# Byte-range dependency tracking in place of arena fences, in a hybrid decoder layer

**Profiler page.** One profiled execution on the slowest core, in us unless ns is written; L12 is line 12 of the kernel. 1 busy time (PEld: TensorE's weight loads), 2 busy tenths in 40 slices (PEclk: granted clock), 3 DMA queues, 4 the chain that ended last, 5 costly groups with the idle time before them and its releaser, 6 DMA issues.

```text
span 12572.5 us, 165439 instructions; the slowest of 8 cores (12468.8 to 12572.5 us)
## 1 busy us (share of the span) xinstructions
PE 8957.9 (71%) x56096; PEld 4292.5 (34%) x56096; DVE 4940.2 (39%) x11221; ACT 4057.8 (32%) x6960; POOL 536.0 (4%) x1223
## 2 busy tenths in 40 slices
PE   2656768767667776777767677676876767678688
PEld 1323333333333333333323333333432333333333
DVE  2424443334353343432444443344334444434342
ACT  0303325243132423415223142422522233152441
POOL 0100000000000000000000000000000000000000
PEclk7877879888778888888878798887987878898777
DMA  8471231312213122130222313022031221213112
GB/s 132 86 145 63 86 107 35 109 51 71 106 54 124 46 104 76 59 115 21 101 92 71 109 51 122 35 88 105 31 113 63 102 79 71 106 45 112 55 48 99
DMA packets 158074, 1033.57 MB, mean 82 GB/s; under 512 B 18144, under 2 KB 26336, under 8 KB 51040
## 3 DMA queue, kind: packets, MB, share of 16 engines
q1 hardware_dynamic: 154800, 969.51, 21.7%
q0 software_dynamic: 2448, 53.48, 3.5%
HBM read 1042.84 MB, written 87.03 MB: 90 GB/s over the span
## 4 chain that ended last, share of the span: by engine, by line
PE 64%; DVE 12%; ACT 11%; issue 8%; DMA 2%; another core or an unknown queue 2%; POOL 1%; DVEq 1%; ACTq 0%; POOLq 0%; SPq 0%
PE psum L198 64%; ACT arena L198 11%; DVE arena L198 10%; POOL arena L198 1%; DMA wring<-wbf 1%; DVE oretT L198 1%; DVEq L194 1%; DMA out<-arena 0%; DMA arena<-cb 0%; DVE Rst L198 0%; DMA arena<-x 0%; DVE hT L198 0%; ACTq L194 0%; ACT tabs L198 0%
## 5 line engine op out<-in xcount | busy, mean ns | idle before, releaser
L198 ACT ACTIVATE arena<-psum 128x1024 bf16<-128x1024 f32 (+4 forms) x4048 | 2894.0, 722 | 4634.9 <-PE psum L198 4426.2
L198 PE MATMUL psum<-wring,hT 128*128 128x512 bf16 (+1 forms) x9216 | 2506.3, 434 | 159.9 <-DVE arena L198 121.0
L198 PE MATMUL psum<-cb_s,arena 128*128 128x128 bf16 (+1 forms) x5120 | 588.4, 274 | 2118.8 <-ACT arena L198 1320.2
L198 DVE TENSOR_TENSOR arena<-psum,arena 128x512 f32<-128x512 f32 (+2 forms) x1568 | 1037.7, 662 | 1988.2 <-PE psum L198 1875.3
L198 PE MATMUL psum<-hT,wring 128*128 128x512 bf16 x6144 | 1426.7, 396 | 162.7 <-DMA wring<-wbf 137.4
L198 DVE TENSOR_TENSOR arena<-arena 128x512 bf16<-128x512 f32 (+5 forms) x2240 | 1203.6, 537 | 853.9 <-ACT arena L198 682.4
L198 PEld LDWEIGHTS psum<-wring,hT 128*128 128x128 bf16 x9216 | 993.1, 111 | 1474.5 <-issue 798.7
L198 PE MATMUL psum<-wring,arena 128*128 128x512 bf16 x5376 | 1228.2, 384 | 60.1 <-DVE arena L198 37.4
L198 PEld LDWEIGHTS psum<-cb_s,arena 128*128 128x128 bf16 (+1 forms) x5120 | 441.3, 123 | 2399.3 <-issue 2359.4
L198 ACT ACTIVATE arena<-arena 128x1024 bf16<-128x1024 f32 (+1 forms) x480 | 490.0, 1038 | 1503.6 <-DVE arena L198 1008.6
L198 PEld LDWEIGHTS psum<-hT,wring 128*128 128x128 bf16 x6144 | 621.0, 101 | 950.7 <-issue 316.3
(11 more groups left out here) (90 smaller groups left out, 6676.2 us busy)
## 6 DMA issues: line engine op xcount, KB each, us to landing
wring<-wbf SPq DMA_DIRECT2D x816, 1024.0 KB, 4.9
arena<-x SPq DMA_DIRECT2D x128, 512.0 KB, 4.5
wbf<-wpack POOLq DMA_DIRECT2D x51, 1024.0 KB, 57.4
out<-arena SPq DMA_DIRECT2D x64, 512.0 KB, 4.4
arena<-p SPq DMA_DIRECT2D x64, 128.0 KB, 4.3
arena<-cb SPq DMA_DIRECT2D x1, 3728.0 KB, 46.5
cf_s<-cf SPq DMA_DIRECT2D x1, 876.0 KB, 6.9
posi<-posl SPq DMA_DIRECT2D x1, 32.0 KB, 6.6
```

Source lines behind the costliest of these rows:

```text
L198: inst = getattr(eobj, mname)(*margs, **mkw)
```

**Timings so far.**

- time, median of 2 runs: 12838.44 us (12504.93 and 13171.94)
- profiled execution: 12573.54 us; span of its slowest core 12572.5 us
- PE busy: 8957.9 us (71%)
- DVE busy: 4940.2 us (39%)
- ACT busy: 4057.8 us (32%)
- POOL busy: 536.0 us (4%)
- chain that ended last: PE 64%, DVE 12%, ACT 11%, issue 8%, DMA 2%
- mean granted TensorE clock: 0.834 of full speed on the slowest core

**Task.**

```python
h = rms_norm(x, norm_mix_g[i])
proj = h @ w_in[i]
(rq, rk, rv, rg, nq, kc, vc, ksl, vsl, kw, vw, ngate) = jnp.split(proj, split_points, axis=-1)
...
o_ret = retention(rq, rk, rv, rg, ret_gn_g[i]) @ w_ret_o[i]
...
# nsa, per query block: three softmax branches over q, weighted by gates
p_c = masked_softmax(s_c, c_end[None, :] <= t[:, None], -1)        # compressed keys
score = jnp.where(forced, FORCE_SCORE, jnp.where(valid, imp, -1.0))
_, sel = lax.top_k(score, n_sel)                                   # selected blocks
p_s = masked_softmax(s_s, s_mask, (-2, -1))
p_w = masked_softmax(s_w, w_mask, -1)                              # window of 512
return gb[0][..., None] * o_c + gb[1][..., None] * o_s + gb[2][..., None] * o_w
...
# retention, per chunk of 128 tokens and head; then a normalisation per head
o = inner @ v + (q @ R) * xi;  R = g_chunk * R + (k * zeta).T @ v
o32 = ((o32 - mu) * lax.rsqrt(var + RMS_EPS)) * gn_g
return (o32 * jax.nn.silu(g)).astype(dt)
...
g_ret, g_nsa = jnp.split(jax.nn.sigmoid(h @ w_merge_gate[i]), 2, axis=-1)
x = x + (g_ret * o_ret + g_nsa * o_nsa) @ w_out[i]
x = x + jnp.square(jax.nn.relu(rms_norm(x, norm_mlp_g[i]) @ w_mlp_up[i])) @ w_mlp_down[i]
x = x + (p[i] @ w_ple_proj[i]) * jax.nn.sigmoid(rms_norm(x, norm_ple_g[i]) @ w_ple_gate[i])
return rms_norm(x, norm_final_g)
```

**Patch.** The fence is no longer set. Each operation's arguments are searched for views of the arena; a view becomes one interval of bytes from its lowest to its highest address, and that interval a run of granules of 64 words (256 bytes). For every granule the last writer and its readers since are kept, and an operation depends on them in addition to the named keys. Loads and stores of the residual get four DMA semaphores each, one per token tile, where they had two and one. The allocation of the arena stays as it was.

```diff
+    GRAN = 64
+
+    def _arena_deps(self, call, deps, idx):
+        mname, margs, mkw = call
+        items = [("out" if (i == 0 and mname in ("memset", "memzero")) else "in", a) for i, a in enumerate(margs)]
+        items += list(mkw.items())
+        touched = []
+        for kname, ap in items:
+            t = getattr(ap, "tensor", None)
+            if t is None or getattr(t, "name", None) != "arena":
+                continue
+            pat = [tuple(p) for p in ap.ap]
+            rowlen = pat[0][0]
+            esz = 4 * self.arena_words // rowlen
+            off = ap.offset % rowlen
+            lo = hi = 0
+            for st_, cnt in pat[1:]:
...
+            b0 = (off + lo) * esz
+            b1 = (off + hi + 1) * esz
+            g0 = b0 // (4 * self.GRAN)
+            g1 = (b1 - 1) // (4 * self.GRAN)
+            touched.append((kname in ("out", "accum_out"), g0, g1))
+        for is_w, g0, g1 in touched:
+            for g in range(g0, g1 + 1):
+                w = self.g_write.get(g)
+                if w is not None:
+                    deps.add(w)
+                if is_w:
+                    r = self.g_read.get(g)
+                    if r:
+                        deps.update(r)
...
         def a_reset():
             astate["off"] = 0
-            P.fence()
...
-                         writes=[("A", "xres", t)], dma_sem="x%d" % (t % 2))
+                         writes=[("A", "xres", t)], dma_sem="xr%d" % t)
...
-                         reads=[("A", "xres", t)], dma_sem="out")
+                         reads=[("A", "xres", t)], dma_sem="out%d" % t)
```

More of the change, by code:

```diff
@@ L67, in __init__ @@
         self.ps_last = {}
+        self.g_write = {}
+        self.g_read = {}
+        self.arena_words = 16 * 1024
         self.touch = {}
@@ L137, in op @@
         assert rec.call is not None
+        self._arena_deps(rec.call, deps, idx)
         self.ops.append(_Op(eng, rec.call, deps, dma_sem, self.seg, ninc))
@@ L150, in op @@
         return idx
+    GRAN = 64
[14 more added lines that the diff above has]
+            for st_, cnt in pat[1:]:
+                ext = st_ * (cnt - 1)
+                if ext < 0:
+                    lo += ext
+                else:
+                    hi += ext
+            b0 = (off + lo) * esz
[12 more added lines that the diff above has]
+                        deps.update(r)
+        for is_w, g0, g1 in touched:
+            for g in range(g0, g1 + 1):
+                if is_w:
+                    self.g_write[g] = idx
+                    self.g_read[g] = []
+                else:
+                    self.g_read.setdefault(g, []).append(idx)
+        deps.discard(idx)
     @staticmethod
@@ L448, in build_program @@
         sinN = sbt("sinN", [128, NT, 64], F32)
-        ARENA_W = 16 * 1024
+        ARENA_W = P.arena_words
         arena = sbt("arena", [128, ARENA_W], F32)
@@ L477, in a_alloc @@
             return v[:, 0:n]
-        for nme in ["cf", "cb", "pos", "x0", "x1", "p0", "p1", "out", "dump"] + ["w%d" % i for i in range(NSLOT)]:
+        for nme in ["cf", "cb", "pos", "x0", "x1", "xr0", "xr1", "xr2", "xr3", "p0", "p1", "out0", "out1", "out2", "out3", "dump"] + ["w%d" % i for i in range(NSLOT)]:
             P.dma_sem(nme)
```

**After the run.** The change made the kernel slower, by much more than forecast: 15093.84 us median of 11 runs (14829.07 to 15386.86) against 13219.19 us median of 10 runs of the kernel before (12504.93 to 13393.01). Even its fastest execution, the profiled one, took longer than the slowest of the kernel before: 14599.7 us, against 12573.54 us in the profiled execution before, a ratio of 1.161.

The account below looks back on a forecast made before the run. Tensor work was taken to bound the kernel (PE 64% of the chain of waits, DVE and ACT 23%). About 12,540 us plus 800 us of retention and attention waits gave 13,340; partly hidden, 13,250 us, range 12,880 to 13,650.

Parts of the forecast that it names:

- the attention term: Attention, pexp buffers sharing granules: two of three Exps wait for the previous tile's PV matmuls, mean 1.50 us, about 400 us.
- a low clock: Attention: the about 400 us over 1,776 tiles was to be less where the clock is low and PE hides it.
- Retention: Retention, statistics buffers sharing granules with y and osb: four stalls per block, 25 us a block, 400 us in all.
- Two stalls of the tensor engine a block: Retention: an odd head's last y transpose waits for the statistics chain two heads on, about 7 us each.
- Two of 5.5 us: Retention: normalising an odd head on DVE waits for the next head's statistics chain, about 5.5 us, two per block.
- The gain: Block start: DVE's 4.22 us wait on the output store goes; sixteen blocks give back about 65 us.
- the serialised final Squares: End of block: ssq and rstd share a granule, each final Square waits for the tile before; about 4 us a block.
- The strongest way to the other side: Whole kernel: PE's other work hides shared granules, only the start-of-block fence shows, 12,480 us; within 2% had chance 0.10.

**Why the prediction had the direction right and the size wrong.**

The forecast was 13,250 us, in a range of 12,880 to 13,650 us, 700 us more than the kernel before; the profiled execution took 14,600 us, 2,030 us more.

**The main cause: false sharing at the edges of the attention's exponential buffers.** Dependencies are now kept for granules of 64 words, and buffers are aligned to 8 words. The three buffers of exponentials begin half a granule off, so each shares a granule with the next and the third with the accumulator behind it. Starting them at a granule boundary, which also moves the buffers behind them, took attention from 4463 us back to 2929 us (before the change 2939 us), and the run to 13,096 us. Aligning only what lies behind them left attention at 4176 us, so the edges of the three buffers themselves are worth 1,247 us. With every buffer at a boundary the kernel took 12,441 to 12,449 us, half a per cent less than before the change.

**The step that failed is the attention term.** It was put at 400 us and measured 1524 us. The place was right: the prediction named the shared granules. The direction of the wait was wrong. It took the Exp of a tile to wait for the V matmuls of the tile before, which would have chained Exp, V matmuls, Exp, with the next scores still hidden under an Exp: 1.72 us for two tiles of three, 1.06 for the third. But the program lists the scores and the Exp of tile n+1 ahead of the V matmuls of tile n. So when those are listed, the granule's last writer is already the next Exp, and the last of the eight V matmuls reads behind it. PE runs in order; while that one matmul waits, the scores of the next tile wait too. The chain became scores, Exp, last V matmul, next scores, with nothing hidden. Exps that had come 1.27 us apart, and were forecast at 1.50 us, came 2.31, 2.32 and 1.54 us apart in the changed kernel's trace, 2.06 on average. Over all attention the last V matmul waited for the Exp in 1,048 of 1,776 tiles, 1,171 us in all, and in none before. Declaring just that read in the kernel before, with its fences and without any tracking, added 1,024 us of attention and the same picture of seven matmuls, a pause of 1.05 us, and one.

**The second attention term was missing from the sum.** The third buffer shares a granule with the start of the accumulator, so Exps into it waited for the chain of VectorE operations that closes a branch: 284.9 us of ACT's waits in attention. Padding that edge, with the edges among the three buffers left as they were, took 287 us off attention. With both meetings declared by hand in the kernel before, attention took 4367 us, 1428 us above its 2939 us; of the last 96 us about half shows in the trace as waits for ACT of the V matmuls over compressed keys (142.8 us, against 89.4 us with the two declared), and the rest is not explained.

**A third part was given no term: the clock.** The sum priced waits at one clock, and named a low clock only as what makes them cost less. In the changed kernel the same matmuls took longer as well. One block's attention, before and with the change (stretch in us, its length, busy time of PE, weight loads, DVE, ACT and POOL, granted clock, DMA share, GB/s):

```profile
2659.30:2906.20 246.90, 204.96 (x1979) 101.08 (x1977) 58.76 (x175) 171.04 (x169) 0.00 (x0) 0.95 0.02 7
```

```profile
2971.20:3363.40 392.20, 252.76 (x1978) 128.02 (x1977) 59.20 (x174) 173.24 (x169) 0.00 (x0) 0.82 0.01 5
```

The work is equal, 1979 and 1978 matmuls; PE is busy 48 us longer, and the granted clock, a mean of time at 1.2 and at 2.4 GHz, is 0.82 of full speed instead of 0.95. Over all attention it went from 0.917 to 0.788; with the three buffers at a granule boundary it was 0.925. PE's own account divides the 1524 us: its waits for ACT rose by 1,000 us (530.6 to 1530.3), and its busy time, for the same matmuls, by 503 us (2318.0 to 2821.0). So about a third of the loss is slower matmuls, which cut across both meetings; no run held the clock while keeping the pauses. The Trainium skill, "TensorE: Matmul & The Clock Gate", tells under "HAM oscillation — how this bites in real kernels" of a kernel in which the wait for DMA after each group of matmuls throttled TensorE again, so that the next group started at the lower clock. The waits here are for ACT and shorter; this case's trace shows the same direction, 0.82 with pauses and 0.95 without.

**Retention was about right.** The forecast was 25 us a block, 400 us in all, from the small statistics buffers of two heads meeting the buffers beside them; it measured 455 us, 28 us a block. Two stalls of the tensor engine a block were forecast at 7 us, and in the changed kernel's trace such a stall is 3.68 us for ACT and then 3.64 us for POOL. Two of 5.5 us were forecast through VectorE: in the blocks read, two waits for it took 9.1 to 9.5 us each, where they had taken 3.0 to 4.6 us. The first half of the long stall, for ACT, is a meeting that the forecast did not name: by their addresses, the output buffer of an odd head ends in the granule in which its `y` begins. The end of the stall is set by the statistics chain all the same. Rounding that one buffer up to 64 words, alone, brought retention from 3275 us to 2810 us (2820 us before the change).

**The gain was about right too, and so was its cancelling.** The fence at the start of a block was forecast to give back 65 us, and the block starts fell by 49.5 us; the serialised final Squares were forecast to take as much again, and merge, MLP and output together rose by 52.8 us (in most blocks from about 274 to 278.5 us; the Squares alone were not tried). The strongest way to the other side, that the waits hide and only the fence shows, at 12,480 us, did not come; but with all buffers aligned the kernel took 12,441 to 12,449 us, so the idea without its shared granules is worth about that.

**What to carry to other kernels.**

A tracker that works in granules needs an allocator that works in the same ones: rounding allocations to the tracker's 64 words turned a loss of 16% (14,600 us against 12,574 us) into a gain of half a per cent. To price a false dependency, list the operations in program order and ask who was the last writer when the reader is listed; in a software-pipelined loop the next tile's write often stands ahead of this tile's read, and the wait then falls on the in-order engine that should run ahead. Before replacing a fence, read what it costs: here one of three showed a wait, 4.22 us a block.

**What the runs showed of the hardware.**

The pauses came with slower matmuls. In attention with the change, TensorE paused 1.05 us at a time for one matmul, and the granted clock of the stage fell from 0.917 to 0.788 of full speed; the stage's matmuls kept it busy 2821 us instead of 2318 us. The trace shows both levels: in one tile of the changed kernel the score matmuls of 512 columns follow each other every 0.42 us, in the next every 0.215 us, which are 1.2 and 2.4 GHz.

```profile
6702.95 0.62 PE L247 MATMUL psum<-arena,cb_s 128*128 128x512 bf16 x1
6703.36 0.63 PE L247 MATMUL psum<-arena,kslT 128*128 128x512 bf16 x1
6703.79 0.63 PE L247 MATMUL psum<-arena,cb_s 128*128 128x512 bf16 x1
...
6704.61 0.38 PE L247 MATMUL psum<-vslA,arena 128*128 128x65 bf16 x7
...
6706.07 0.38 PE L247 MATMUL psum<-arena,cb_s 128*128 128x512 bf16 x1
6706.29 0.38 PE L247 MATMUL psum<-arena,kslT 128*128 128x512 bf16 x1
...
6706.93 0.38 PE L247 MATMUL psum<-vslA,arena 128*128 128x65 bf16 x7
```

Four such matmuls and the start of what follows took 1.66 us at the lower level (6702.95 to 6704.61), and 0.86 us at the higher (6706.07 to 6706.93), so one tile at the lower level costs 0.80 us besides its pause.
